# Layout of the routed tokens in a mixture-of-experts step on Trainium2: natural column order in place of an interleaved one

## The chip, the cores and the metric

The kernel runs on one NeuronCore of a Trainium2 chip. The metric is the time of one execution on the device in microseconds (us). Everything is float32. TensorE is called PE below, its weight loads PEld (a stationary operand is loaded, then a moving operand streams past it), VectorE is DVE, ScalarE is ACT, GpSimd is POOL and SyncE is SP. SP does no arithmetic here: it issues most of the DMAs, in program order, and waits on semaphores between them.

## The reference

Two layers of a hybrid network run over 640 tokens of 1024 features: 512 grid tokens and 128 context tokens. Each layer has a token mixer (a convolution, an attention and a gated DeltaNet part), and then a mixture of experts, which is the part that the change touches:

```
x = x + ga1 * (concat(mixers) @ w_out)
h = rmsnorm(x, g2) * (1 + sc2) + sh2                 # modulated norm
pg = softmax(h @ wg + bg); g = argmax(pg)            # one of 4 groups
le = (h @ we + be)[experts of group g]
w, i = top2(softmax(le));  w = w / sum(w) * pg[g]    # two of the group's 4 experts
hid = silu(h @ w1[e]) * (h @ w3[e])                  # 1024 -> 256, for the token's two experts e
y = sum over the two experts of w * (hid @ w2[e])    # 256 -> 1024
x = x + ga2 * y
```

There are 16 experts. `w1[e]` and `w3[e]` are 1024x256, `w2[e]` is 256x1024.

## The kernel before

The residual `xT` and the normalized tokens `hT` lie transposed: 128 features on the partitions, 8 feature tiles, 640 tokens along the free axis. The experts want tokens in rows, so that they can be sorted by expert. The stages between the output projection and the experts are these, in the order of the code.

**Output projection and router logits** (PE, lines 1178 to 1236). `gemm` tiles m = 0 to 7 write 128 rows of the projection each, with 8 steps k of one 512-column and one 128-column matmul. Between them `raw_logits(k)` multiplies the finished tile k of `xT` by the router's weights. It uses only 32 of PE's columns: the tile k writes to the partitions 32*(k%4) to 32*(k%4)+31 of one bank. Tiles 0 to 3 are issued ahead of m = 5, tiles 4 and 5 ahead of m = 7, tile 6 inside m = 7 at k = 5, and tile 7 behind the projection.

**Turning the tokens** (PE lines 1240 to 1248, ACT lines 1758 to 1765). For each of 5 chunks `c_` of 128 tokens, PE turns 8 tiles of `hT` with transposes into 1024 columns of PSUM, in one of two places. `copy_turned` on ACT copies them to `htok`. It writes them in an interleaved order: feature 8*p + b goes to column 128*b + p. PE may turn chunk c_ only when the copy of chunk c_-2 is done. After them PE computes the ranks of the tokens (lines 1251 to 1254), which DVE waits for, and then clears four banks (line 1259), for which it waits on the last copy.

**The shift** (SP lines 688 to 699, DVE `shift_tokens`, line 2316). The modulated norm's shift, a row of 1024, must be laid out like `htok`. SP writes it to `shift_rows` in DRAM with 16 small DMAs (8 blocks by 2 token groups), waits until they have landed, and reads it back broadcast to 128 partitions. `shift_tokens` scales a chunk of `htok` and adds the row.

**Sorting** (POOL line 2539, PE line 1326). POOL scatters the rows of `htok` to `xs` in DRAM, sorted by expert in blocks of 128 rows. The first two blocks do not take this way: PE gathers them with one-hot matrices straight from `htok`, already transposed (line 1326, 80 matmuls). Their experts are expert 0 and the expert `e` of block 1.

**The loop over blocks** (PE `pair`, line 1275). Two blocks q = 0, 1 are worked on in a pair. `up(q)` multiplies the transposed block `xgT[q]` by w1 and w3 of its expert, which stand side by side in `ring[q]` (line 1288). `turn_hidden(q)` transposes the result (line 1294): it reads `hid` with a step of 2 elements. `turn_block(q)` transposes the next block `xg[q]` (line 1272, 8 transposes of 128x128), and `down(q)` multiplies by w2 (line 1303). ACT copies what was turned, DVE multiplies and empties PSUM, and SP loads the weights and blocks one pair ahead. With this input the two layers have 8 and 9 pairs in use, 34 blocks.

**Order of the features.** The matmuls over the features take tile k of the tokens and tile k of the weights. SP's `up_load` reads the weights with `(p k) n -> p k n`: partition p gets the 8 neighbouring rows 8*p to 8*p+7, 8 KB in one piece. So tile k has the features 8*p + k, which is what the interleaved `htok` holds in 128 neighbouring columns, and `turn_block` reads 128 neighbouring columns of `xg`.

The order of the work is written out by hand in each engine's program. Semaphores named by `need(signal, n)` are the only links between them.

## Time and profile before

| | |
|---|---|
| time, median of 3 runs | 1738.76 us (1734.71 to 1739.84) |
| time of the profiled execution | 1733.84 us |
| its span, first to last instruction | 1732.0 us |
| granted TensorE clock, mean | 0.938 |
| PE busy | 1551.6 us (90%) |
| DVE / ACT / POOL busy | 751.2 / 454.5 / 234.3 us |
| DMA | 322.66 MB, 186 GB/s over the span |

The span leaves out what lies before the first and after the last instruction, 1.8 us here. The busy time of PE is a sum over very different stages. The loops over blocks are 657 to 842 us in the first layer and 1481 to 1687 us in the second. The turning of tokens and the routing lie just before them, at 615 to 657 and 1445 to 1481 us. A matmul of float32 data appears as two records in the trace, each with its own weight load; a transpose appears as one.

### The profile page before, as it was taken

The numbers are of one execution on the slowest core, as the hardware profiler recorded it, in microseconds if no ns is written. First come the engines' busy times: TensorE is split into PE (matmuls) and PEld (weight loads), VectorE is DVE, ScalarE is ACT, GpSimd is POOL, SyncE is SP. The second block draws the span as 40 slices with busy tenths as digits, with TensorE's granted clock in tenths as the row PEclk, the third lists the DMA queues.
The fourth block names the chain that finished last, engine by engine and source line by source line (L and its number), as shares of the span: only waits on it lengthen the run. The fifth ranks groups of instructions, "written<-read, shape, count | busy, mean of one in ns | idle before, by whom it ended". The sixth has DMA issues, their size and how long they took to land. (4 is left out here: it accounts for less than half of the span.)

```text
span 1732.0 us, 22977 instructions
## 1 busy us (share of the span) xinstructions
PE 1551.6 (90%) x8657; PEld 980.0 (57%) x8657; DVE 751.2 (43%) x1594; ACT 454.5 (26%) x887; POOL 234.3 (14%) x434
## 2 busy tenths in 40 slices
PE   6899999968988989999589999986888899999993
PEld 3555565548875565455365556655787556555443
DVE  2279633556653150111245983265576415011116
ACT  2211323352312131222141123334331312122212
POOL 0211200034530030000220000002453002000002
PEclk9999999878899999999799999997889999999996
DMA  9369975743224248999441205283313502999965
GB/s 335 124 199 286 257 223 181 283 96 43 41 70 129 97 179 325 373 365 366 187 172 49 95 27 158 73 325 86 53 28 76 136 0 106 366 363 372 365 246 194
DMA packets 116113, 322.66 MB, mean 186 GB/s; under 512 B 19652, under 2 KB 32262, under 8 KB 101174
## 3 DMA queue, kind: packets, MB, share of 16 engines
q1 hardware_dynamic: 83376, 249.20, 42.4%
q0 software_dynamic: 12928, 49.29, 8.9%
q10 hardware_dynamic: 19718, 22.92, 3.8%
q8 instruction: 62, 1.02, 0.3%
q14 instruction: 29, 0.24, 0.1%
HBM read 254.51 MB, written 62.91 MB: 183 GB/s over the span
## 5 line engine op out<-in xcount | busy, mean ns | idle before, releaser
L845 PE MATMUL ps<-hreg,ring 128*128 128x512 f32 x768 | 395.6, 597 | 5.6 <-ACT hreg L1455 5.6
L846 PEld LDWEIGHTS ps<-hreg,ring 128*128 128x128 f32 x768 | 146.4, 191 | 184.4 <-issue 184.4
L1288 PE MATMUL ps<-ring,tok 128*128 128x512 f32 x544 | 238.1, 596 | 4.1 <-ACT tok L1802 4.1
L1288 PEld LDWEIGHTS ps<-ring,tok 128*128 128x128 f32 x544 | 103.8, 191 | 135.1 <-issue 130.3
L846 PE MATMUL ps<-hreg,ring 128*128 128x128 f32 x768 | 147.8, 274 | 0.0
L1303 PE MATMUL ps<-ring,work 128*128 128x512 f32 x272 | 122.4, 592 | 0.0
L845 PEld LDWEIGHTS ps<-hreg,ring 128*128 128x128 f32 x768 | 117.1, 193 | 7.5 <-issue 7.4
L2385 DVE TENSOR_TENSOR work<-work,ps 128x256 f32<-128x256 f32 x34 | 14.3, 422 | 244.0 <-ACT work L1786 244.0
L1935 DVE SCALAR_TENSOR_TENSOR mixA<-cin_reg,small,mixA 128x655 f32<-128x655 f32 x120 | 107.1, 895 | 0.0
L2389 DVE COPY zs<-ps 128x1024 f32<-128x1024 f32 x34 | 41.6, 1225 | 119.1 <-PE ps L1303 119.1
L1949 DVE SCALAR_TENSOR_TENSOR tmp_reg<-mixb_reg,small,tmp_reg 128x642 f32<-128x642 f32 x96 | 84.7, 882 | 0.0
L1303 PEld LDWEIGHTS ps<-ring,work 128*128 128x128 f32 x272 | 49.0, 190 | 48.8 <-issue 48.8
L2545 POOL DMA_INDIRECT hreg<-ys,slots x10 | 12.5, 1255 | 422.9 <-ACTq L1815 420.4
L1209 PE MATMUL ps<-dnT,ring 128*128 128x512 f32 x128 | 66.0, 597 | 0.0
L2497 POOL COPY dsm<-cst 128x128 f32<-128x128 f32 x10 | 3.1, 308 | 456.5 <-DMA ring<-diag_own 456.5
L2539 POOL DMA_INDIRECT xs<-dnT,slots x20 | 25.8, 1290 | 271.1 <-issue 138.6
L1508 ACT ACTIVATE mixb_reg<-ps 128x512 f32<-128x512 f32 x24 | 14.3, 598 | 174.0 <-PE ps L846 174.0
L2234 DVE SCALAR_TENSOR_TENSOR xT<-ps,small,xT 128x512 f32<-128x512 f32 x16 | 12.0, 751 | 102.0 <-PE ps L1210 102.0
L1786 ACT ACTIVATE work<-ps 128x256 f32<-128x256 f32 x34 | 13.1, 384 | 162.1 <-PE ps L1288 162.0
L798 PE MATMUL ps<-ring,small 128*32 128x512 f32 x368 | 48.6, 650 | 6.2 <-DMA ring<-in_w_mod 5.2
L2505 POOL TENSOR_TENSOR dsm<-dsm 128x120 f32<-128x120 f32 (+4 forms) x150 | 48.3, 322 | 11.8
L1370 PE MATMUL ps<-cst,hreg 128*128 128x128 f32 x80 | 16.1, 368 | 37.0 <-DVE hreg L2410 37.0
(375 smaller groups left out, 2557.2 us busy)
## 6 DMA issues: line engine op xcount, KB each, us to landing
ring<-in_w SPq DMA_DIRECT2D x102, 1024.0 KB, 9.1
ring<-in_w_mod SPq DMA_DIRECT2D x23, 2048.0 KB, 11.8
ring<-in_w_in SPq DMA_DIRECT2D x12, 2048.0 KB, 15.0
tok<-xs SPq DMA_DIRECT2D x34, 512.0 KB, 10.7
ys<-zs ACTq DMA_DIRECT2D x34, 512.0 KB, 7.9
xs<-zero POOLq DMA_DIRECT2D x8, 1792.0 KB, 19.6
ys<-zero POOLq DMA_DIRECT2D x8, 1664.0 KB, 18.3
ring<-diag_own SPq DMA_DIRECT2D x80, 128.0 KB, 5.0
```

Of the source, the lines that this page charges most:

```text
L798: ins = mm(bank(bnk)[32 * j:32 * j + 32], condT[:, k, :], w[:, k, :], start=k < 4, stop=k >= 4)
L845: mm(o[:, 0:TS], lhs(k), rhs(k)[:, 0:TS], start=k == 0, stop=k == nk - 1)
L846: ins = mm(o[:, TS:T], lhs(k), rhs(k)[:, TS:T], start=k == 0, stop=k == nk - 1)
L1209: mm(gslot(gg % 2)[:, 0:TS], lhs, mix(k)[0], start=k == 0, stop=k == KD - 1)
L1288: ins = mm(bank(2 + q), xgT[q][:, k, :], w, start=k == 0, stop=k == KD - 1)
L1303: ins = mm(bank(4 + 2 * q + n), hidT[:, P * f:P * (f + 1)], ring[2][:, 2048 * q + D * f + 512 * n:2048 * q + D * f + 512 * n + 512], start ...
L1370: ins = turn(ps[:, o:o + P], yg[0][c_][:, P * k:P * (k + 1)], ident)
L1935: last[t] = count(V.scalar_tensor_tensor(mixA[:, t, :], src, w, mixA[:, t, :], ALU.mult, ALU.add))
L1949: ins = V.scalar_tensor_tensor(out, src, w, out, ALU.mult, ALU.add)
L2389: V.tensor_copy(ysb[q], ps[:, 2048 + 1024 * q:3072 + 1024 * q]).then_inc(y_out.sem, 1)
L2505: ins = G.tensor_tensor(rest, rest, prod, ALU.subtract)
L2539: G.indirect_dma_start(xs, ix, htok[:, c_, :], None).then_inc(xs_written.sem, 16)
```

## The change

Tokens are now kept in natural column order. Four things follow in the code, and a fifth edit stands beside them.

- `copy_turned` copies 1024 columns straight, without rearranging.
- The shift row is written to DRAM in natural order, by 2 DMAs instead of 16. The semaphore's totals follow (288 becomes 64, 256 becomes 32).
- The weights of the first two blocks are read with `(k p) n -> p k n`: partition p gets the rows 128*k + p, in 8 pieces of 1 KB. All other blocks keep `(p k) n`.
- So `turn_block` has to pick the features 8*p + k out of a block whose columns are in natural order: it reads every 8th column, a step of 32 bytes. Its unused argument `a` is gone.
- `raw_logits` of tiles 4 and 5 move from ahead of m = 7 to k = 5 within it, where tile 6 already stands.

```diff
-                def up_load(q, e):
+                def up_load(q, e, order="(p k) n -> p k n"):
                     dst = ring[q][:, :].rearrange("p (m k n) -> p m k n", k=KD, m=2)
                     for m, w in enumerate((w1, w3)):
-                        sp.dma_start(dst[:, m], w[l, e].rearrange("(p k) n -> p k n", k=KD)).then_inc(ring_loaded[q], 16)
+                        sp.dma_start(dst[:, m], w[l, e].rearrange(order, k=KD)).then_inc(ring_loaded[q], 16)
...
-                up_load(0, 0)
+                up_load(0, 0, "(k p) n -> p k n")
                 need(mod2_ready, 1)
-                for b in range(KD):
-                    for i in range(2):
-                        dst = bass.AP(tensor=shift_rows, offset=(l * 2 + i) * D + P * b, ap=[[1, P // KD], [P // KD, KD], [1, 1]])
-                        sp.dma_start(dst, mod[b:P:KD, 24:24 + KD, i:i + 1], allow_slow_non_contiguous=True)\
-                            .then_inc(shift_moved.sem, 16)
-                need(shift_moved, 256)
+                for i in range(2):
+                    dst = bass.AP(tensor=shift_rows, offset=(l * 2 + i) * D, ap=[[1, P], [P, KD], [1, 1]])
+                    sp.dma_start(dst, mod[:, 24:24 + KD, i:i + 1], allow_slow_non_contiguous=True).then_inc(shift_moved.sem, 16)
+                need(shift_moved, 32)
...
-                up_load(1, e)
+                up_load(1, e, "(k p) n -> p k n")
...
                     if m == KD - 1:
-                        for k in range(4, 6):
-                            raw_logits(k)
                         mm(ps[:, 2048:2048 + NCH], zero[:, :], cst[:, C_ONE:C_ONE + NCH], start=True, stop=False)
...
                         if m == KD - 1 and k == 5:
-                            raw_logits(6)
+                            for q in range(4, 7):
+                                raw_logits(q)
...
-                def turn_block(q, a=0):
+                def turn_block(q):
                     for k in range(KD):
-                        ins = turn(ps[:, a + P * k:a + P * (k + 1)], xg[q][:, P * k:P * (k + 1)], ident)
+                        ins = turn(ps[:, P * k:P * (k + 1)], xg[q].rearrange("p (m k) -> p k m", k=KD)[:, k], ident)
                     ins.then_inc(xg_turned.sem, 1)
...
                 def copy_turned(c_):
                     need(ht_turned, c_ + 1)
-                    out = htok[:, c_, :].rearrange("p (b k a) -> p k a b", k=KD, b=KD)
-                    src = ps[:, 1024 * (c_ % 2):1024 * (c_ % 2) + D].rearrange("p (k a b) -> p k a b", k=KD, b=KD)
-                    A_(out, src, ACT.Copy).then_inc(ht_raw.sem, 1)
+                    A_(htok[:, c_, :], ps[:, 1024 * (c_ % 2):1024 * (c_ % 2) + D], ACT.Copy).then_inc(ht_raw.sem, 1)
```

On PE, at the start of tile m = 7 of the output projection, before (`xT` is the residual, `work` holds the router's weights, `ring` those of the projection, `zero` a tile of zeros):

```order
L1210 MATMUL ps<-dnT,ring 128x128
L1182 MATMUL ps<-xT,work 32x512
L1183 MATMUL ps<-xT,work 32x128
L1182 MATMUL ps<-xT,work 32x512
L1183 MATMUL ps<-xT,work 32x128
L1195 MATMUL ps<-cst,zero 128x5
L1209 MATMUL ps<-mixA,ring 128x512
L1210 MATMUL ps<-mixA,ring 128x128
```

The same place after the change, where lines 1206 and 1207 are the projection and 1191 the tile of zeros:

```order
L1207 MATMUL ps<-dnT,ring 128x128
L1191 MATMUL ps<-cst,zero 128x5
L1206 MATMUL ps<-mixA,ring 128x512
L1207 MATMUL ps<-mixA,ring 128x128
L1206 MATMUL ps<-mixA,ring 128x512
```

The two logit products no longer stand there. On PE at step k = 5 of the same tile, after the change (lines 1180 and 1181 are `raw_logits`):

```order
L1206 MATMUL ps<-dnT,ring 128x512
L1207 MATMUL ps<-dnT,ring 128x128
L1180 MATMUL ps<-xT,work 32x512
L1181 MATMUL ps<-xT,work 32x128
L1180 MATMUL ps<-xT,work 32x512
L1181 MATMUL ps<-xT,work 32x128
L1180 MATMUL ps<-xT,work 32x512
L1181 MATMUL ps<-xT,work 32x128
```

Three products now stand in a row where one stood. The transposes of `turn_block` and the copies of `copy_turned` keep their places; only the addresses that they touch differ.

## Rows read from the trace of the kernel before

**Rows 1.** Loops: stretch, busy PE, PEld, DVE, ACT, POOL, clock, DMA share, GB/s.

```profile
657.00:857.00 200.00, 184.40 (x544) 91.22 (x544) 28.07 (x34) 39.61 (x58) 6.55 (x7) 0.96 0.84 319
1481.00:1695.00 214.00, 205.51 (x612) 101.98 (x612) 29.64 (x36) 44.09 (x64) 1.93 (x2) 0.99 0.87 334
```

**Rows 2.** Who PE waited for in each loop: total, times, longest.

```profile
PE ps L1288 <- ACT tok L1802: 2.0, 1, 2.0
```

**Rows 3.** PE in order of time, one pair: start, duration, line, count.

```profile
677.60 1.04 PE L1272 MATMUL ps<-cst,tok 128*128 128x128 f32 x8
678.47 3.60 PE L1303 MATMUL ps<-ring,work 128*128 128x512 f32 x8
681.91 13.90 PE L1288 MATMUL ps<-ring,tok 128*128 128x512 f32 x32
695.64 0.39 PE L1294 MATMUL ps<-cst,work 128*128 128x128 f32 x2
695.87 1.04 PE L1272 MATMUL ps<-cst,tok 128*128 128x128 f32 x8
```

**Rows 4.** Weight loads of lines 1272 and 1294: shortest/median/longest ns.

```profile
L1272 PEld LDWEIGHTS ps<-cst,tok x272: 139/141/150, 672.9 to 1682.7; 128*128 128x128 f32 x136
L1294 PEld LDWEIGHTS ps<-cst,work x68: 194/196/199, 672.4 to 1681.8; 128*128 128x128 f32 x68
```

**Rows 5.** PE where each 128-column load serves 2 moving columns.

```profile
635.96 1.95 PE L804 MATMUL ps<-cst,tmp_reg 128*128 128x2 f32 x16
```

**Rows 6.** ACT's copies of 1024 columns, interleaved (1762) and straight (1802).

```profile
L1762 ACT ACTIVATE dnT<-ps x10: 1917/1952/2031, 616.8 to 1454.3; 128x1024 f32<-128x1024 f32 x10
L1802 ACT ACTIVATE tok<-ps x4: 1017/1020/1024, 655.3 to 1479.9; 128x1024 f32<-128x1024 f32 x4
```

**Rows 7.** DVE's reductions: 2295 reads with a step of 4 elements.

```profile
L2295 DVE TENSOR_REDUCE small<-small x2: 274/278/281, 617.9 to 1448.0; 128x20 f32<-128x80 f32 x2
L2347 DVE TENSOR_REDUCE work<-work x4: 236/236/239, 627.6 to 1458.6; 128x5 f32<-128x80 f32 x4
L2340 DVE TENSOR_REDUCE work<-work x2: 420/420/421, 626.2 to 1456.6; 128x16 f32<-128x256 f32 x2
```

**Rows 8.** First layer, turning of tokens in order of time.

```profile
616.83 9.03 ACT L1762 ACTIVATE dnT<-ps 128x1024 f32<-128x1024 f32 x5 [1.54 <-PE ps L1247]
...
625.92 3.70 PE L1259 MATMUL ps<-hreg,zero 128*128 128x512 f32 x8 [1.23 <-ACT dnT L1762]
```

**Rows 9.** Second layer, the same place up to the gathering matmuls.

```profile
1455.15 0.24 DVE L2333 TENSOR_REDUCE work<-ps 128x16 f32<-128x80 f32 x1 [1.19 <-PE ps L1254]
...
1459.93 0.34 DVE L2358 SCALAR_TENSOR_TENSOR mixA<-work,mixA 128x128 f32<-128x128 f32 x1
...
1461.55 0.81 PE L1326 MATMUL ps<-mixA,dnT 128*128 128x256 f32 x3
```

**Rows 10.** PE around the logit products of tiles 4 and 5, then 6.

```profile
598.25 1.06 PE L1182 MATMUL ps<-xT,work 128*32 128x512 f32 x4
...
599.46 0.39 PE L1195 MATMUL ps<-cst,zero 128*128 128x5 f32 x2
...
605.29 1.05 PE L1182 MATMUL ps<-xT,work 128*32 128x512 f32 x2
...
606.48 1.13 PE L1209 MATMUL ps<-dnT,ring 128*128 128x512 f32 x2
```

**Rows 11.** SP's queue behind the first up weights, first layer.

```profile
524.54 10.45 SPq L693 DMA_DIRECT2D shift_rows<-small  x16
```

**Rows 12.** SP's queue, second layer: weights of block 1; blocks 2, 3 and their landing.

```profile
1471.43 0.84 SPq L672 DMA_DIRECT2D ring<-in_w  x2
...
1486.96 0.81 SPq L726 DMA_DIRECT2D tok<-xs  x2
...
DMA to landing us min/median/max: 3.5/3.9/4.3
```

**Rows 13.** The page's DMA issues, 2 KB pieces: count, size, median to landing.

```profile
ring<-in_w_mod SPq DMA_DIRECT2D x23, 2048.0 KB, 11.8
```

More of the change, by code:

```diff
@@ L420, in build @@
         sq_added = signal("sq_added", 6)
-        shift_moved = signal("shift_moved", 288)
+        shift_moved = signal("shift_moved", 64)
         ht_raw = signal("ht_raw", NCH)
@@ L2314, in shift_tokens @@
                     need(ht_raw, c_ + 1)
-                    need(shift_moved, 288)
+                    need(shift_moved, 64)
                     V.scalar_tensor_tensor(htok[:, c_, :], htok[:, c_, :], r_col[:, c_:c_ + 1], shift_row[c_ // 4], ALU.mult, ALU.add)\
```

## The prediction, made before the changed kernel ran

> **What bounds the kernel now.** I read four things, in this order. First the chain of waits that ended last: it covers only the end of the span and says nothing of the places that change, so I went by stages instead. Second, the busy time by stretch [rows 1]. In the two loops over blocks PE is busy for 184.4 us and 205.5 us. The rest of the first stretch (657 to 857) is not the loop's: the loop ends at 841.7, and 657.3 to 841.7 is 184.4 us. So PE has no idle time in the loop. DMA moves 319 and 334 GB/s there, which is much, but it need not set the pace. Third, the waits of PE [rows 2]: in each loop there is one, of 2.0 us, ahead of the first matmul. No transfer, no DVE and no ACT instruction is ever waited for after it. Fourth, one pair in order of time [rows 3]. Line 1288 takes 695.64 - 681.91 = 13.73 us, and each of the two halves that follow takes 0.23 us for line 1294 (695.64 to 695.87) and 681.91 - 677.60 = 4.31 us for lines 1272 and 1303. A pair is 22.8 us, and each line begins where the one before it has streamed out. The reader is to see a stage in which each ns added to PE's stream is a ns added to the kernel, 34 blocks long. The granted clock is 0.96 and 0.99 of 2.4 GHz in it.
>
> The stages ahead of the loops are different [rows 8, 9]: PE turns tokens and waits for ACT's copies, one after the other. There a shorter copy counts.
>
> **The change, part by part.**
>
> *1. The transposes read every 8th column.* Each block has 8 in line 1272, and 34 blocks have 272. Now 8 take 678.47 - 677.60 = 0.87 us from start to start, 109 ns each [rows 3]. That is what the moving identity needs: line 1303 has 8 records of 512 columns in 3.44 us, 430 ns each, and a quarter of it is 108 ns. The weight load of the next transpose lies under the moving stream of the present one, as long as it is shorter than 109 ns in throughput. Its record has a fixed part as well, so throughput must be taken from differences. With 128 neighbouring columns a load takes 141 ns, and with a step of 2 elements, in line 1294, 196 ns [rows 4]. Taking it that time goes with the pieces of 16 bytes (4 elements) that are touched, 32 and 64 of them, the difference gives 55/32 = 1.72 ns a piece and a fixed 86 ns. A step of 8 elements touches 128 pieces: 220 ns, a record of 306 ns. One place shows what PE does when loads set its pace [rows 5]: 16 loads of 128 columns with almost nothing to stream take 1.95 us, at most 122 ns each, the last one's latency included. The fixed 86 ns does not show between loads. So the transposes would be spaced by about the load's variable part.
>
> Two other engines show the same cost for touching a new piece with every element. DVE's reduction with a step of 4 takes 278 ns for 80 elements against 236 [rows 7], 0.53 ns more for each; the plain rate is (420 - 236)/176 = 1.05 ns, so 1.57 ns an element, and 128 of them are 201 ns. ACT's interleaved write takes 1952 ns against 1020 [rows 6], 0.91 ns more for each of 1024; with at most 1020/1024 = 1.0 for the plain one, 1.7 to 1.9 ns, and 128 are 223 to 244 ns.
>
> Bounds of the spacing: from below 109 ns, nothing lost, if 8 bytes are fetched at a time, since then a step of 2 has the full cost already and line 1294 kept PE's pace. From above the whole record with its fixed part exposed, 306 ns. The cost for 272 transposes is then 0 to 272 x 197 ns = 54 us. I take 214 ns, between DVE's 201 and PE's own 220, nearest to the latter: 272 x 105 ns = **28.6 us**.
>
> A rule of the Trainium skill bears on this: "Advanced Engine Details and Errata", section SBUF Cachelines, says that consecutive reads should meet the same 16-byte line at least twice to hide the memory's access, and that a new line with each access is paid for. By it a step of 2 (two hits a line) would be the last free one and a step of 8 is not free. The trace agrees in that a step of 4 costs DVE 42 ns [rows 7], and differs in that a step of 2 already lengthens PE's load [rows 4]. By it the sum would come out as mine.
>
> *2. The copies of the turned tokens.* 10 copies of 1.95 us become copies of 1.02 us [rows 6]. What this is worth is read from the waits. First layer [rows 8]: the first copy begins at 616.83 in either case. The second follows at once, to 618.9. From then on PE may turn a chunk only when the copy two before it is done. Turning takes 1.1 us (8 x 109 ns and the last one's own length), a wake-up some 0.2 us, and copies and turnings overlap by one chunk: I get 620.2, 621.3 and 622.5 for the ends of the last three copies, against 616.83 + 9.03 = 625.86. PE also has the ranks to compute after the last turning, 12 short records or some 1.3 us from 621.6 on. So it starts line 1259 at 623.0 in place of 625.92: 2.9 us won. In this layer PE alone carries the work from there to the loop, with no wait but the 2.0 us. Second layer [rows 9]: DVE is late next. It waited 1.19 us for the ranks, and this goes, so its first one-hot tiles are ready at 1460.27 - 1.19 = 1459.1. PE may start gathering at 1459.3 in place of 1461.55: 2.2 us won. Sum **-5.1 us**; bounds -2 (only DVE's wait goes in each) and -6.
>
> *3. The logit products.* The two products of tiles 4 and 5 take from 598.25 to 599.46, 1.21 us; the one of tile 6 takes from 605.29 to 606.48, 1.19 us [rows 10]. They write to different groups of 32 columns and run side by side. So three at one place cost what one does, and the group ahead of m = 7 goes whole: 1.2 us a layer, with PE as the bound there, **-2.4 us**. Bounds 0 and -2.6. What the products need, the finished tiles, is there earlier.
>
> *4. The shift row.* SP issued 16 DMAs in 10.45 us and now issues 2, some 1.3 us [rows 11]. They move the same 2048 elements of 4 bytes. The row is wanted when the first copy of tokens is done, near 617.9, 83 us after the last issue. What hides it is the output projection; it costs 0. If this cover were gone it would be some 9 us a layer in our favour.
>
> *5. Weights in pieces of 1 KB.* Only blocks 0 and 1 of each layer. Block 0's are issued over 130 us ahead. Block 1's are issued at 1471.43 in the second layer [rows 12], and its matmuls begin half of 13.9 us behind the loop's start at 1481, at 1488. 2 MB in pieces of 2 KB land 11.8 us after issue [rows 13], which is 1483. With PE 3.4 us earlier and the issue 2.4 us earlier, 3.6 us are left. Cost 0; if the time went by pieces it would be 23.6 us and a wait of some 8 us. The scatter of the tokens shares the queues. Blocks 2 and 3 were issued at 1486.96, landed within 4.3, and are wanted at 1495: 3.8 us are left, of which 1 goes.
>
> **The sum.** 1733.8 (the profiled execution) + 28.6 - 5.1 - 2.4 = 1754.9 us. That execution lay 4.9 us under the median of the three runs. On the median it is 1738.8 + 21.1 = 1759.9; since the lowest run is at 1734.7, I say **1759 us**.
>
> **The rivals.**
>
> *A. The strided load stays hidden.* For it: line 1294 with its step of 2 keeps the pace (two of them in 0.23 us), and a fetch of 8 bytes explains both loads [rows 4]. Against it: DVE and ACT, which slow down at 16 bytes and above [rows 6, 7]. The time: 1738.8 - 7.5 = 1731, to 1732 with a few ns a transpose. This is the case on the other side. The place is line 1272, and it decides where a transpose costs less than 7.5/272 = 28 ns more, that is, a spacing under 137 ns. The Trainium skill gives a rule of this kind in "TensorE: Matmul & The Clock Gate", section LDWEIGHTS: a load takes its columns divided by 1.2 per ns, whatever else. By it 128 columns are 107 ns, and the time would be this rival's.
>
> *B. The load costs half.* If a load of 128 pieces took 150 to 185 ns, as it would if part of it ran ahead under line 1294 and between blocks, the cost is 11 to 21 us and the time 1742 to 1752.
>
> *C. Loads or pieces beyond the estimate.* A spacing of 250 ns or more (ACT's upper rate), a late block 1, or both: 38 us + 0 to 8 us - 7.5, so 1770 to 1778. With the whole record exposed it is 1738.8 + 54 - 7.5 = 1785.
>
> *D. The loop was held by DMA and hides the slower PE.* DMA share is 0.84 and 0.87. But PE never waits for a transfer [rows 2]; at full hiding the time would be 1731. I give it 2 in 100.
>
> **Chances.** Forecast 0.72 (1752 to 1768), rival A 0.13, B 0.07, C 0.06, D 0.02. What a measurement of this kernel can tell from no change is about 0.3%, 5 us here. Of A and D (1731 to 1732, 7 us under) most lies beyond it: faster 0.11, same 0.06, slower 0.83. The range for 8 in 10 has the forecast and B: 1743 to 1769; the forecast's own is 1752 to 1768.
>
> **What the changed kernel's profile would show.** Line 1269 (now `turn_block`) has loads of about 300 ns in place of 141 and 8 transposes in 1.7 to 1.8 us in place of 0.87; a pair takes 24.5 us in place of 22.8; PE's time in both loops grows by 13 and 15 us. ACT's copies take 1.02 us and PE's line for clearing banks starts 2 to 3 us earlier behind the first copy. At m = 7 of the projection one group of logit products is left, still 1.2 us long. I am wrong if the loads stay near 196 ns, if the transposes are not spaced by their loads, or if PE begins to wait for weights in the loop.

## The result, and the profile after

The changed kernel takes **1727.56 us**, the median of 7 runs (1724.81 to 1733.69). The kernel before takes 1740.74 in the 7 runs on record for it (1734.71 to 1747.19). The ratio is 0.9929, with a 95% interval of 0.9907 to 0.9951: faster by 8.5 to 16 us. The forecast was 1759 with a range of 1743 to 1769, so both the sign and the range missed.

The lines of the changed kernel stand a few lines higher than before: 1269 is the old 1272 (transposes of tokens), 1285 the old 1288, 1291 the old 1294, 1300 the old 1303, 1244 the old 1247, 1256 the old 1259, 1323 the old 1326, 1757 the old 1762.

First the place that the forecast hung on. This is PE of the changed kernel in order of time (start, duration, line, count), to be read beside [rows 3]:

```profile
651.18 14.00 PE L1285 MATMUL ps<-ring,tok 128*128 128x512 f32 x32 [2.03 <-ACT tok L1797]
...
669.80 1.06 PE L1269 MATMUL ps<-cst,tok 128*128 128x128 f32 x8
670.70 3.60 PE L1300 MATMUL ps<-ring,work 128*128 128x512 f32 x8
674.13 13.90 PE L1285 MATMUL ps<-ring,tok 128*128 128x512 f32 x32
687.87 0.39 PE L1291 MATMUL ps<-cst,work 128*128 128x128 f32 x2
688.09 1.06 PE L1269 MATMUL ps<-cst,tok 128*128 128x128 f32 x8
```

Eight transposes take 670.70 - 669.80 = 0.90 us, 112 ns each, where they took 0.87 before and were forecast at 1.7 to 1.8. The one wait of 2.0 us ahead of the loop is still there, and none comes behind it. The weight loads of the two lines with a step, in shortest/median/longest ns, to be read beside [rows 4]:

```profile
L1269 PEld LDWEIGHTS ps<-cst,tok x272: 191/193/199, 665.1 to 1673.0; 128*128 128x128 f32 x136
L1291 PEld LDWEIGHTS ps<-cst,work x68: 194/195/198, 664.6 to 1672.1; 128*128 128x128 f32 x68
```

The load with a step of 8 has the record of the load with a step of 2, 193 ns, not the 306 of the forecast.

Next the turning of tokens in the first layer (beside [rows 8]) and in the second (beside [rows 9]):

```profile
613.58 1.02 ACT L1757 ACTIVATE dnT<-ps 128x1024 f32<-128x1024 f32 x1 [2.03 <-PE ps L1244]
615.28 1.02 ACT L1757 ACTIVATE dnT<-ps 128x1024 f32<-128x1024 f32 x1 [0.68 <-PE ps L1244]
616.50 2.01 ACT L1757 ACTIVATE dnT<-ps 128x1024 f32<-128x1024 f32 x2 [0.20 <-PE ps L1244]
618.71 1.02 ACT L1757 ACTIVATE dnT<-ps 128x1024 f32<-128x1024 f32 x1 [0.20 <-PE ps L1244]
619.79 1.55 PE L1256 MATMUL ps<-hreg,zero 128*128 128x512 f32 x3
...
1450.93 0.34 DVE L2353 SCALAR_TENSOR_TENSOR mixA<-work,mixA 128x128 f32<-128x128 f32 x1
1451.33 0.92 PE L1323 MATMUL ps<-mixA,dnT 128*128 128x256 f32 x3 [1.70 <-DVE mixA L2353]
```

The copies take 1.02 us instead of 1.95. In this profile it is now ACT that waits for PE, and PE turns all 40 tiles of the first layer in one go, a part of them at a granted clock of 0.50:

```profile
611.98 6.69 PE L1244 MATMUL ps<-cst,hreg 128*128 128x128 f32 x40
```

In the second layer PE waits 1.70 us for DVE's one-hot tiles: DVE is next, as the prediction had it. The logit products (beside [rows 10]):

```profile
601.52 1.07 PE L1180 MATMUL ps<-xT,work 128*32 128x512 f32 x6
...
602.74 1.12 PE L1206 MATMUL ps<-dnT,ring 128*128 128x512 f32 x2
```

Three products take 602.74 - 601.52 = 1.22 us, what one or two took before.

### The profile page after: what moved, and what is told of

The parts are those of the page before. It is cut to its first block and busy times, and to the rows that moved or that the text cites. A ratio compares the mean times of both kernels' runs of the same rounds, so it can differ in the third digit from the quotient of the medians.

```text
span 1723.0 us, 22949 instructions
## 1 busy us (share of the span) xinstructions
PE 1547.8 (90%) x8657; PEld 978.4 (57%) x8657; DVE 749.6 (44%) x1594; ACT 447.2 (26%) x887; POOL 234.3 (14%) x434
## 3 DMA queue, kind: packets, MB, share of 16 engines
q8 instruction: 62, 1.02, 0.3%
## 5 line engine op out<-in xcount | busy, mean ns | idle before, releaser
L2534 POOL DMA_INDIRECT xs<-dnT,slots x20 | 25.8, 1291 | 268.7 <-issue 137.0
L1505 ACT ACTIVATE mixb_reg<-ps 128x512 f32<-128x512 f32 x24 | 14.4, 598 | 174.0 <-PE ps L844 174.0
L1367 PE MATMUL ps<-cst,hreg 128*128 128x128 f32 x80 | 16.3, 372 | 36.5 <-DVE hreg L2405 36.4
```

Source lines behind the costliest of these rows:

```text
L2534: G.indirect_dma_start(xs, ix, htok[:, c_, :], None).then_inc(xs_written.sem, 16)
```

## The experiments

**The changed kernel once more, and its halves.** The first run repeats the changed kernel; the second is the kernel before with only the logit products moved.

```diff
-                        for k in range(4, 6):
-                            raw_logits(k)
 ...
-                            raw_logits(6)
+                            for q in range(4, 7):
+                                raw_logits(q)
```

The third is the changed kernel with this edit taken back, so that only the layout differs from the kernel before.

> The changed kernel once more, beside the partial ones below. Its trace accounts for 7.5 us by stages (2.4 to 2.5 us a layer from the copies, 1.2 to 1.3 us a layer from the logit products), the timed runs gave 13 us. Theory S (the change wins its 7.5 us, the rest is where the clock of single executions fell): over more rounds the ratio tends to 0.9957 and comes out between 0.992 and 0.997. Theory U (another part wins what the stages do not show, such as the fewer DMAs of the shift row): the ratio stays near 0.993, and the parts alone show where.

> The kernel before with the logit products of tiles 4, 5 and 6 together at k = 5, and nothing else. Both theories: one group of 1.2 us less per layer, 2.4 us in all, ratio 0.9986. It would be 1.000 if three products at one place took longer than one.

> The changed kernel with the logit products where they stood before. Theory S: 5 us faster than the kernel before, ratio 0.997. Theory U: all but 2.4 us of the 13 us, ratio 0.994.

Measured: 1728.37 us, ratio to before 0.9928 (0.99 to 0.9956), for the repeat; 1734.55, ratio 0.9954 (0.9937 to 0.9971), for the logit products alone; 1731.83, ratio 0.9954 (0.9929 to 0.9979), for the layout alone. The result repeats, and each half is faster than the kernel before. The layout alone, transposes included, is a gain: the 28.6 us were not there.

Two readings in this are not clean. The logit products were to win 2.4 us, ratio 0.9986, and the timed runs give 5 to 11 us, so that expectation missed. The trace of the run has the forecast's share: from the first logit product to the start of the last sum of squares it takes 33.6 and 33.7 us in the two layers, 1.4 and 1.3 us less than before. What the timed runs win beyond that is in no stage that the edit touches. And the two theories of the first run aren't told apart: layout alone allows both, and the 0.9957 of the first theory lies just outside the interval of the repeat.

**The shift row by 16 DMAs.** The changed kernel with the row written in 16 pieces:

```diff
-                for i in range(2):
-                    dst = bass.AP(tensor=shift_rows, offset=(l * 2 + i) * D, ap=[[1, P], [P, KD], [1, 1]])
-                    sp.dma_start(dst, mod[:, 24:24 + KD, i:i + 1], allow_slow_non_contiguous=True).then_inc(shift_moved.sem, 16)
+                for b in range(KD):
+                    for i in range(2):
+                        dst = bass.AP(tensor=shift_rows, offset=(l * 2 + i) * D + 16 * b, ap=[[1, 16], [P, KD], [1, 1]])
+                        sp.dma_start(dst, mod[16 * b:16 * b + 16, 24:24 + KD, i:i + 1], allow_slow_non_contiguous=True)\
+                            .then_inc(shift_moved.sem, 16)
```

> The changed kernel with the shift row written by 16 DMAs of 16 partitions each, in natural order, in place of 2. Theory S: the DMAs lie under the output projection, the time is that of the changed kernel run beside it within 0.1%. Theory U: it is 3 to 6 us slower than that, since the 14 more issues or their small packets are what the kernel before paid for.

Measured: 1726.84 us, ratio 0.9928 (0.9899 to 0.9956), the changed kernel's time. The number of DMAs is worth nothing here. The forecast's small figure for it was off, though. SP's queue, of the changed kernel and then of this one:

```profile
520.88 5.74 SPq L692 DMA_DIRECT2D shift_rows<-small  x2
```

```profile
519.94 13.75 SPq L693 DMA_DIRECT2D shift_rows<-small  x16
```

Two DMAs took 5.74 us to issue, not 1.3, and 16 took 13.75. In both SP's next entry starts at 537, so nothing followed from it.

**Neighbouring columns, 1 KB pieces throughout.** Natural row order for all experts' weights, and no strided transpose:

```diff
-                def up_load(q, e, order="(p k) n -> p k n"):
+                def up_load(q, e, order="(k p) n -> p k n"):
 ...
-                        ins = turn(ps[:, P * k:P * (k + 1)], xg[q].rearrange("p (m k) -> p k m", k=KD)[:, k], ident)
+                        ins = turn(ps[:, P * k:P * (k + 1)], xg[q][:, P * k:P * (k + 1)], ident)
```

> The changed kernel with contiguous transposes in the loop, and with all up weights read in 1 KB pieces to match, so that features and weights still agree. Theory of 8-byte fetches: loads of 141 ns, 8 transposes in 0.87 us, 34 x 0.03 = 1 us less on PE. The 1 KB pieces: if pieces of 1 KB move at the rate of 8 KB ones the time is 1 us under the changed kernel; if not, PE begins to wait for ring loads in the loop, where DMA share is 0.88 already, and each 1% of it costs 4 us: I expect 0 to 20 us more.

Measured: 1729.68 us, ratio 0.9944 (0.9919 to 0.997). With every up weight in 1 KB pieces PE waits for no transfer in either loop, and the time is the changed kernel's. The edit changes two things at once, but the trace keeps them apart: the second layer's up products span 195.8 us, as in the kernel before, against 196.2 in the changed kernel. So the pieces cost nothing there, and the step of 8 costs 0.4 us.

**A step of 4.** Every 4th column is turned, with rows of weights in an order that goes with it:

```diff
-                        ins = turn(ps[:, P * k:P * (k + 1)], xg[q].rearrange("p (m k) -> p k m", k=KD)[:, k], ident)
+                        ins = turn(ps[:, P * k:P * (k + 1)], xg[q].rearrange("p (h m k) -> p h k m", h=2, k=4)[:, k // 4, k % 4], ident)
```

> The changed kernel with transposes that read every 4th column (16 bytes) in place of every 8th, and the up weights of blocks 2 and later read in two pieces of 4 KB per partition to match. Theory of 8-byte fetches: loads of about 193 ns and 8 transposes in 0.90 us, as with a step of 8. Theory of 16-byte pieces met once: the same as a step of 8 as well, whatever that is; a theory in which the cost grows with distance expects loads between 193 and 196 ns only by chance. Time within 0.3% of the changed kernel.

Measured: 1733.54 us in its one run, 6 us or 0.35% above the changed kernel's median, where at most 0.3% was expected; its loops account for 2 of the 6 us. The line's loads, and one group of transposes:

```profile
L1273 PEld LDWEIGHTS ps<-cst,tok x272: 206/210/212, 669.8 to 1682.5; 128*128 128x128 f32 x136
```

```profile
669.93 1.13 PE L1273 MATMUL ps<-cst,tok 128*128 128x128 f32 x8
670.90 3.60 PE L1304 MATMUL ps<-ring,work 128*128 128x512 f32 x8
```

Eight take 0.97 us, 121 ns each: a step of 4 costs more than a step of 8 (112 ns), though either touches a new 16-byte piece with each element. The count of pieces doesn't set what a transpose costs, and the expected 193 ns and 0.90 us, of either theory, missed.

**Two probes.** Both are the changed kernel with extra PE work ahead of the first layer, on columns of one constant tile read with a step. The first has 16 transposes for each step of 1, 2, 4, 8, 16, then matmuls with 2 moving columns on a strided weight tile, then matmuls with a strided moving operand. The second gives each case a line of its own and 128 moving columns:

```diff
+                    for _ in range(48):
+                        turn(bank(7, P), cst[:, 0:P * 8:8], ident)
 ...
+                    for _ in range(24):
+                        mm(bank(7, P), cst[:, 0:P * 8:8], cst[:, 0:P], start=True, stop=True)
 ...
+                    for _ in range(24):
+                        mm(bank(7, P), ident, cst[:, 0:P * 8:8], start=True, stop=True)
```

> The changed kernel with a stretch of extra PE work ahead of the first projection: 64 transposes to raise the clock, then 16 transposes each whose stationary tile is read with a step of 1, 2, 4, 8 and 16 float32 elements, then 16 matmuls each with two moving columns and the same five steps in the stationary tile, then 16 matmuls of 128 moving columns each with the five steps in the moving tile. Only spacings and load durations are read, not the time. Theory of 8-byte fetches: transposes are spaced by 0.11 us at every step, loads take about 141 ns at step 1 and about 195 ns at every step from 2 on, and the matmuls with two columns are spaced by 0.11 us at every step. Theory of 16-byte pieces (the one of the prediction): from step 4 on loads take 300 ns and are spaced by 0.2 us in all three series of stationary reads. For the moving side the first theory expects the pace of step 1 (0.11 us a record) at every step.

> The changed kernel with a stretch of extra PE work of its own ahead of the first projection, all at full clock if it holds: 48 transposes for each step of 1, 2, 4, 8, 16 elements in the stationary tile; 24 float32 matmuls of 128 moving columns (two records each) for the same steps in the stationary tile; 24 for steps of 1, 2, 3, 4, 8 elements in the moving tile. In the first probe transposes kept 0.12 us at all steps, and matmuls whose moving tile had a step of 4 or more were spaced by 0.22 us a record. Theory of two sides (the stationary read is never slower than 0.118 us for 128 elements, the moving read pays per 16-byte piece): transposes 0.110 us at step 1 and 0.112 to 0.118 at all others, matmuls with strided stationary tiles 0.11 us a record at every step, matmuls with strided moving tiles 0.11 at steps 1 and 2, and 0.22 at 4 and 8; step 3 between them if pieces are what counts (0.16), 0.22 if only a step above 2 counts. Theory that the pace of the first probe came from the falling clock: all series are spaced by 0.11 us where the granted clock is 1.

The first probe: its transposes are spaced by 109, 120, 121, 112 and 113 ns for the steps of 1, 2, 4, 8 and 16. Its matmuls with 2 moving columns ran at the lower clock (see the last section) and still pay from a step of 4 on, with only 2 columns to stream: there the price is the load's. Neither of the two theories held: the theory of 8-byte fetches has the transposes right and these matmuls wrong, the other the reverse. The second probe, PE in order of time, granted clock 1.00 throughout. Transposes with a step of 1, 2, 4, 8, 16 are lines 837 to 845; plain matmuls with that step in the stationary operand 847 to 855; with a step of 1, 2, 3, 4 in the moving operand 857 to 863, and with a step of 8 line 865. Each line has 48 records:

```profile
57.68 5.40 PE L837 MATMUL ps<-cst 128*128 128x128 f32 x48
62.92 5.92 PE L839 MATMUL ps<-cst 128*128 128x128 f32 x48
68.68 5.98 PE L841 MATMUL ps<-cst 128*128 128x128 f32 x48
74.50 5.53 PE L843 MATMUL ps<-cst 128*128 128x128 f32 x48
79.86 5.60 PE L845 MATMUL ps<-cst 128*128 128x128 f32 x48
85.30 5.52 PE L847 MATMUL ps<-cst 128*128 128x128 f32 x48
90.66 5.82 PE L849 MATMUL ps<-cst 128*128 128x128 f32 x48
96.31 11.36 PE L851 MATMUL ps<-cst 128*128 128x128 f32 x48
107.51 11.58 PE L853 MATMUL ps<-cst 128*128 128x128 f32 x48
118.92 10.65 PE L855 MATMUL ps<-cst 128*128 128x128 f32 x48
129.41 5.52 PE L857 MATMUL ps<-cst 128*128 128x128 f32 x48
134.77 5.61 PE L859 MATMUL ps<-cst 128*128 128x128 f32 x48
140.22 8.48 PE L861 MATMUL ps<-cst 128*128 128x128 f32 x48
148.52 11.05 PE L863 MATMUL ps<-cst 128*128 128x128 f32 x48
159.40 11.38 PE L865 MATMUL ps<-cst 128*128 128x128 f32 x48
```

and the loads of four of these lines, a transpose with a step of 8 and plain matmuls with 2, 4 and 8:

```profile
L843 PEld LDWEIGHTS ps<-cst x48: 191/193/203, 74.4 to 79.6; 128*128 128x128 f32 x48
L849 PEld LDWEIGHTS ps<-cst x48: 196/196/198, 90.5 to 96.1; 128*128 128x128 f32 x48
L851 PEld LDWEIGHTS ps<-cst x48: 308/330/330, 96.2 to 107.1; 128*128 128x128 f32 x48
L853 PEld LDWEIGHTS ps<-cst x48: 334/335/336, 107.4 to 118.6; 128*128 128x128 f32 x48
```

The difference of two starts, divided by 48, is the spacing of records (the last line's is taken from the starts of its own records). In ns:

| step | transpose | plain, stationary | plain, moving |
|---|---|---|---|
| 1 | 109 | 112 | 112 |
| 2 | 120 | 118 | 114 |
| 3 | | | 173 |
| 4 | 121 | 233 | 227 |
| 8 | 112 | 238 | 233 |
| 16 | 113 | 219 | |

The expectation that a strided stationary operand costs nothing for any kind of PE instruction missed; on the moving side it was right. So the forecast's price exists, but for another instruction. A plain matmul whose weights are read with a step of 8 has a load of 335 ns and a spacing of 238; the forecast said 306 and 214. It had taken these numbers for transposes, which pay 3 ns. And where it does hold, it goes by the pieces of 16 bytes touched: 64 of them (step 2) are nearly free, 96 (step 3, moving side only) take 173 ns, 128 (steps of 4 and more) take 219 to 238, 1.7 to 1.9 ns a piece.

That is the rule of the Trainium skill in "Advanced Engine Details and Errata", section SBUF Cachelines: two hits on a 16-byte line hide the access, a new line each time does not. The trace agrees for plain matmuls on either side (118 against 233 ns at steps of 2 and 4) and differs for transposes (120 against 121).

**The same in the loop.** Lines 1269 of the changed kernel, and of the version with neighbouring columns, as a plain matmul with the identity. This is the edit of the changed kernel; the other has `xg[q][:, P * k:P * (k + 1)]` as its operand and natural row order for all up weights:

```diff
-                        ins = turn(ps[:, P * k:P * (k + 1)], xg[q].rearrange("p (m k) -> p k m", k=KD)[:, k], ident)
+                        ins = mm(ps[:, P * k:P * (k + 1)], xg[q].rearrange("p (m k) -> p k m", k=KD)[:, k], ident, start=True, stop=True)
```

> The tokens of a block are turned by plain matmuls against the identity in place of transposes; tokens and weights as in the version with neighbouring columns. Theory (a strided stationary operand is dear for plain matmuls and not for transposes): the loads read 128 neighbouring columns, so each turning is two records at about 112 ns instead of one at 109: 8 turnings take 1.8 us in place of 0.87, 272 x 0.115 = 31 us over the 1729.7 of that version, 1761. Rival (plain matmuls are dear in themselves): over 1790.

> The changed kernel with the tokens of a block turned by plain matmuls against the identity in place of transposes, the columns read with a step of 8. Theory: as in the second probe, a load's record is 335 ns and the records are 238 ns apart, two for each turning: 8 turnings take 3.8 us in place of 0.90, 272 x (476 - 112) = 99 us over 1727.6, 1827. Rival (the probe's price belongs to its own surroundings, one constant tile read over and over): 8 turnings take 1.8 us as with neighbouring columns, 1758.

Measured: 1758.43 us with neighbouring columns and 1824.66 with a step of 8, one run each, where 1761 and 1827 were expected. PE in order of time, of the first and then of the second:

```profile
670.64 1.95 PE L1269 MATMUL ps<-cst,tok 128*128 128x128 f32 x16
672.43 3.60 PE L1300 MATMUL ps<-ring,work 128*128 128x512 f32 x8
```

```profile
672.96 3.96 PE L1269 MATMUL ps<-cst,tok 128*128 128x128 f32 x16
676.76 3.60 PE L1300 MATMUL ps<-ring,work 128*128 128x512 f32 x8
```

1.79 us and 3.80 us for eight turnings, where transposes take 0.87 and 0.90. Over 272 turnings the step costs plain matmuls 272/8 x (3.80 - 1.79) = 68 us, and the kernel is 66 us longer; it costs transposes 1 us. This shows three things: the loop passes a slower PE on in full, so rival D is out; the place and the data (gathered tokens or a constant) don't matter; with a step of 8 it is the kind of instruction that decides. The Trainium skill advises in "Perfetto Trace Analysis", section Transposes, to use a transpose and not a matmul for turning. The trace agrees: eight turnings take 1.79 us against 0.87 with neighbouring columns and 3.80 against 0.90 with strided ones, and the single runs lie 29 and 97 us above the medians of their twins with transposes.

**The shift of one chunk later, fillers in the waits.** Three tries to gain more or to find out what the waits cost. In the changed kernel the second chunk's tokens are shifted behind the ranks:

```diff
-                for c_ in range(2):
-                    shift_tokens(c_)
+                shift_tokens(0)
 ...
-                    if c_ >= 2:
+                    if c_ >= 1:
```

In the kernel before, transposes that nobody reads fill PE's waits for the copies, 6 ahead of each of three and 10 ahead of the last:

```diff
+                        for _ in range(6):
+                            turn(ps[:, 3840:3968], cst[:, 0:P], ident)
```

In the changed kernel, one matmul that nobody reads fills PE's wait for DVE ahead of the logit products of the last tile:

```diff
+                mm(ps[:, 2560:3072], zero[:, :], cst[:, 0:512], start=True, stop=True)
```

> The changed kernel with the shift of the second chunk of tokens moved behind the computation of the slots on DVE. In the second layer PE waits 1.70 us for DVE's first one-hot tiles, and this takes 1.24 us of DVE work out of the way: 1.2 us less in the second layer, nothing in the first, where PE computes modulation rows at that time. Ratio to the changed kernel 0.9993. It would be nothing, or slower, if the scatter on POOL or its landing became the bound.

> The kernel before with idle PE time filled in the turning of tokens: 6 extra transposes ahead of each of the three waits for a copy (0.66 us) and 10 ahead of the wait for the last copy (1.1 us). No other work is changed, and the fillers fit in the waits of 0.7 and 1.2 us, so that by the work alone the time is the same (ratio 1.000, at most 0.5 us more). Theory G (the gaps let the granted clock fall in that stage, and the change won more than its 7.5 us because it closed them): 1 to 4 us faster than the kernel before. Theory N (the extra gain has another place): the same.

> The changed kernel with one extra float32 matmul of 512 columns (0.86 us) in the 1.19 us in which PE waits for DVE's last tile of the residual, ahead of the small products of the router. In the changed kernel's profile the first two chunks of tokens after this place are turned at the lower clock (1.7 us each in place of 0.9). If the extra work keeps the clock up there, 1.6 us are won in the first layer and up to 1.6 in the second, ratio to the changed kernel 0.998 to 0.999; if the clock falls for another reason, nothing is won and nothing lost.

Measured: 1728.2 us, ratio 0.9948 (0.9927 to 0.9969), for the later shift: no gain over the changed kernel, and PE still waits 1.6 us for the one-hot tiles. 1736.9, ratio 0.9982 (0.9963 to 1.0), for the kernel before with fillers: 3 us by the ratio, with an interval from nothing to 6, so that neither theory is out. In its one profile the stage from the sums of squares to the loop takes 45.1 us at a clock of 0.92 in the first layer, within what the kernel before takes, and 35.6 us at 0.95 in the second, 0.8 us less than before at its best. 1728.18, ratio 0.9944 (0.9922 to 0.9967), for the changed kernel with one filler. In its one profile the clock is 1.00 through the first layer's stage, which takes 39.7 us against 40.4. In the second layer nothing differs, and the median shows no gain. The run with the layout alone has a clock of 1.00 there too, without a filler, so the filler isn't shown to be the cause. None of the three beats the changed kernel.

**More profiles of the two kernels.** One profile of each was too few for stages whose clock varies.

> The kernel before, unchanged, for a second profile. Its stages show how much one execution differs from another: the stretch from the sums of squares to the gathering matmuls took 23.3 us in the first layer of the first profile, and 20.8 to 22.5 in seven profiles with straight copies. Theory G expects 23 to 26 us here and a lower granted clock in it; all other stages differ by their clock alone.

> The kernel before, unchanged, for a third profile of it. Theory (the part of the gain that no stage of the two first profiles shows is the granted clock in the turning stages, which falls behind PE's waits for the copies and not always equally long): from the end of the squares' sums to the first matmul of the loop it takes 43 to 47 us in the first layer and 36 to 38 in the second. Rival (that part lies elsewhere): 42.8 and 36.4 as in the first profile.

> The changed kernel, unchanged, for a third profile of it. Both theories: 40.4 and 34.0 us from the end of the squares' sums to the first matmul of the loop, as in its two profiles so far; the clock at 0.79 in the 8 us of the turning.

The stage runs from the last sum of squares to the first matmul of the loop. These are its rows in the first layer, with the granted clock in the third column from the end: three profiles of the kernel before, three of the changed kernel, then the layout alone and the changed kernel with one filler.

```profile
614.49:657.30 42.81, 37.06 (x225) 27.56 (x224) 22.17 (x77) 13.32 (x14) 13.02 (x10) 1.00 0.62 242
613.05:659.39 46.34, 41.78 (x225) 31.06 (x225) 22.14 (x77) 13.49 (x14) 13.00 (x10) 0.89 0.60 236
615.22:659.95 44.73, 40.18 (x225) 29.43 (x225) 22.15 (x77) 13.52 (x14) 13.00 (x10) 0.92 0.63 245
610.76:651.18 40.42, 38.26 (x226) 29.20 (x225) 22.05 (x77) 9.49 (x14) 13.02 (x10) 0.96 0.62 228
616.09:656.51 40.42, 38.25 (x225) 29.20 (x224) 22.08 (x77) 9.46 (x14) 13.01 (x10) 0.96 0.62 231
605.55:647.50 41.95, 39.80 (x225) 30.86 (x224) 22.16 (x77) 9.50 (x14) 13.01 (x10) 0.92 0.60 223
608.88:648.63 39.75, 36.98 (x225) 27.52 (x225) 22.08 (x77) 9.31 (x14) 13.00 (x10) 1.00 0.63 234
609.88:649.62 39.74, 36.98 (x226) 27.53 (x225) 22.07 (x77) 9.31 (x14) 13.02 (x10) 1.00 0.62 227
```

Before, the stage takes 42.8, 46.3 and 44.7 us; changed, it takes 40.4, 40.4 and 42.0. In the second layer it is 36.4, 38.0 and 36.4 against 34.0 in all three, at clocks of 0.91, 0.87 and 0.91 against 0.95. Where the clock is 1.00 throughout, the change is worth 42.8 - 39.7 = 3.1 us in the first layer; the rest of the difference comes and goes with the clock. The profile on which the forecast rested was the quickest of the three in the first layer. Two expectations missed by some us: the changed kernel's third profile was to take 40.4 again and takes 42.0, and the second profile of before needs 26.8 us up to its first gathering matmul where 23 to 26 were expected.

## Why the prediction was wrong

**Step 1, the transposes with a step of 8: wrong, and nearly the whole miss.** The failed step is the price of one transpose. The prediction took the 55 ns between the loads with steps of 1 and 2 [rows 4] as the cost of 32 further 16-byte pieces, and carried this on to 128 pieces: a record of 306 ns, a spacing of 214, 105 ns more for each, 28.6 us. Measured: a record of 193 ns, a spacing of 112, 3 ns more for each, 272 x 3 = 0.8 us. The loops confirm it: in the three profiles of before, the second layer's up products span 195.8 us from the first to the last, in those after 196.2.

Two points fit two theories, and the row of the step of 2 had a second reading, which the prediction named as rival A and held at 0.13: a transpose's load pays once for any step and no more. What decided for the wrong one was the likeness to DVE and ACT [rows 6, 7]. That likeness exists, for plain matmuls. But the line in question holds transposes, and PE need not follow DVE or ACT. DVE's row was weaker than it was read, too: line 2295 also makes 20 results from its 80 elements where line 2347 makes 5, so its 42 ns are not shown to be the step's. The one row about a step on PE, a transpose with a step of 2 that keeps its pace, couldn't decide either: the second probe has a plain matmul at nearly full pace with a step of 2 as well (118 ns), and at half pace with 4 (233). No row that the prediction shows has a step of 4 or more on PE. The price was open between nothing and 28.6 us, and 0.13 for the one side was too little. Rival A's rule, 8 bytes fetched at a time, isn't shown either: it would have made plain loads as cheap at a step of 4 as at 2, if it were one rule for all loads.

The exposure part of that step, that each ns added to PE in the loop is a ns of the kernel, was right: the two runs with plain matmuls show it with 66 us for 68.

**Step 2, the copies: right, somewhat low on the mean.** (The end of the sums is taken at the start of the last one.) Forecast: PE starts the clearing of banks 623.0 - 614.5 = 8.5 us behind the end of the sums in the first layer, and it does so after 9.0, 9.0 and 10.6 us; after 8.4 where the clock is 1.00 (the layout alone, and the run with one filler). In the second layer gathering was to start at 1459.3 - 1444.6 = 14.7 us, and it starts after 1451.3 - 1436.9 = 14.4, with DVE as what it waits for. Against the first profile of before that is 2.4 us in each layer, 4.8 where 5.1 were forecast. On the means of three profiles it is 3.7 and 2.9 us, 6.6. The rest goes with the granted clock, which in this stage is 0.92 on the mean of the three profiles and two layers before and 0.95 after; at 1.00 in both, the first layer gives the 3.1 us shown above, where 2.9 were forecast. The other kept profiles say the same: with that of the logit products alone there are four with the old copies (means 44.7 and 37.0 us), and twelve with straight ones and no filler (40.8 and 34.5), a difference of 6.4 us. That PE's waits for the copies lower the clock is not shown; with fillers in them the clock was higher than before in one layer and not in the other.

**Step 3, the logit products: right.** From the first logit product to the end of the sums it takes 35.0 us in each profile before and 33.6 in each after: 1.4 us a layer, 2.8 where 2.4 were forecast. The timed runs of these products alone gave more, 5 to 11 us, which their trace does not account for.

**Steps 4 and 5, the shift row and the 1 KB pieces: right at nothing.** The runs with 16 DMAs and with 1 KB pieces throughout show it. The size given for the issue of two DMAs was not right (5.7 us, not 1.3), and with it the 9 us a layer that the text gives for the case without cover: in the first layer 10.45 - 5.74 = 4.7 us of issuing were saved.

**The sum in its place.** -6.6 for the copies, -2.8 for the logit products, +0.8 for the transposes are -8.6 us. The profiled executions differ by 10.4 on the mean (1733.8, 1736.9, 1737.4 against 1724.8, 1726.9, 1725.3). What is missing lies ahead of the first logit product, where no PE work is changed: it stands at 579.3 us on the mean before and at 577.2 after. That is within the scatter: the changed kernel alone has it from 572.0 (granted clock up to there 0.94) to 582.5 (0.93). The medians of the timed runs differ by 13.2, with an interval of 8.5 to 16, and the repeats and the logit products alone came out on that side as well. Whether some 2 to 4 us of the gain have another cause stays open.

Of the rivals A's time, 1731 to 1732, is the nearest, 3 to 4 us above the measured one. It has the transposes right, by a rule that the probes do not bear out. B and C fall with the price; D falls with the two runs of plain matmuls, since PE's time is passed on in full.

## What to carry to other kernels

Price a strided operand by the kind of PE instruction that reads it: here a transpose took any step up to 16 elements at 3 to 12 ns, a plain float32 matmul twice its time from a step of 4 on. So a reordering of columns can be put into a transpose that is there anyway, and with that take a strided write from ACT. Two points that fit two laws are not a slope: when the term is nearly four times as large as all others together, keep the range open to both laws, or measure one more point on the very instruction, here a transpose with a step of 4 or 8. And profile a kernel more than once before a stage of 40 us is priced to a microsecond, where the granted clock moves in it.

## What the runs showed of the hardware

- A transpose loads 128 neighbouring columns in a record of 140 ns and strided ones in 193 to 212. In the probes a step of 8 or 16 (193, 196) is quicker than one of 2 or 4 (209, 212), and the spacing shows it (112 and 113 against 120 and 121 ns). In the loop the same holds of 4 and 8, but line 1291 with its step of 2, two transposes in a row on another tile, has 195 and a spacing of 109. Why a transpose's load is spared what a plain one pays is open.
- With a step in the moving operand a plain matmul pays as on the other side: 173 ns at a step of 3 and 227 at 4, against 112.
- The price of a strided load did not grow when the clock halved. In the first probe the matmuls with only 2 moving columns, back to back, ran at a granted clock of 0.50, the lower level of 1.2 GHz. These are the 32 records each with a step of 2, 4, 8 and 16 in the stationary operand; the columns are those of the stretches above, without DVE, ACT and POOL, and each stretch counts one record of its neighbour:

```profile
73.06:79.89 6.83, 6.83 (x33) 6.83 (x34) 0.50 0.00 0
79.89:87.33 7.44, 7.44 (x33) 7.44 (x34) 0.50 0.00 0
87.33:94.94 7.61, 7.61 (x33) 7.61 (x34) 0.50 0.00 0
94.94:101.88 6.94, 6.94 (x33) 6.94 (x33) 0.50 0.01 2
```

Divided by 32 they are 213, 233, 238 and 217 ns. A step of 2 takes nearly twice its 118 ns at full clock, but steps of 4, 8 and 16 take what they take at full clock in the second probe (233, 238, 219).
- PE was busy in all of these 29 us, with strided transposes at 1.00 ahead of them. A busy PE is thus no sign of a high clock.
- Products that write to three different groups of 32 columns run side by side: three of them take 1.22 us, where one takes 1.19.
